# Delta preparation begun in the former round, and an attention value product with the turned probabilities as weights

**Profile.** How to read it: one execution, slowest core, us unless ns; L and a number is a source line. 1 busy time by engine, 2 the same in 40 slices (tenths; PEclk the granted TensorE clock), 3 DMA queues, 4 the chain that set the end, 5 groups by cost and what they waited for, 6 DMA issues and landing times.

```text
span 1842.4 us, 43166 instructions
## 1 busy us (share of the span) xinstructions
PE 1726.6 (94%) x18645; PEld 1226.6 (67%) x18645; DVE 1154.6 (63%) x2046; ACT 513.8 (28%) x928; POOL 42.3 (2%) x56
## 2 busy tenths in 40 slices
PE   6989888988999999999999999999789899999998
PEld 2444555454478888888844566665564688888887
DVE  3555474655767787778583556666557685566663
ACT  2533332454033222000023434443321333210001
POOL 0000000100100000000000000000000000000000
PEclk8999989999989999999989999999999899999999
DMA  8211001201735655343212111112204243322331
GB/s 312 86 48 48 25 16 31 92 1 47 228 92 160 183 153 168 115 125 104 77 33 62 46 35 41 41 41 63 95 4 137 62 123 91 92 84 77 92 91 69
DMA packets 212825, 160.61 MB, mean 87 GB/s; under 512 B 13081, under 2 KB 200092, under 8 KB 211485
## 3 DMA queue, kind: packets, MB, share of 16 engines
q1 hardware_dynamic: 201756, 115.91, 22.1%
q0 software_dynamic: 10880, 41.95, 6.7%
HBM read 155.73 MB, written 2.10 MB: 86 GB/s over the span
## 4 chain that ended last, share of the span: by engine, by line
PE 78%; DVE 12%; ACT 5%; DMA 3%; issue 2%; SPq 0%; DVEq 0%; ACTq 0%
PE PS L539 78%; DMA arena<-in_w_mod_dram 3%; DVE arena L1311 1%; ACT arena L2205 1%; DVE arena L1438 1%; ACT arena L2219 1%; ACT hT L1971 1%; DVE arena L1452 1%; DVE rs L1684 0%; DVE arena L1386 0%; DVE arena L1442 0%; DVE xT L1695 0%; ACT arena L2278 0%; ACT rs L1941 0%; ACT rs L1942 0%
## 5 line engine op out<-in xcount | busy, mean ns | idle before, releaser
L539 PE MATMUL PS<-arena 64*64 64x64 f32 (+5 forms) x12520 | 1069.3, 311 | 71.3 <-DVE arena L1452 19.5
L539 PEld LDWEIGHTS PS<-arena 64*64 64x64 f32 (+2 forms) x12520 | 759.6, 147 | 392.6 <-issue 213.4
L539 PE MATMUL PS<-hT,arena 128*128 128x256 f32 (+3 forms) x2720 | 562.3, 489 | 11.6 <-ACT hT L1971 7.3
L539 PEld LDWEIGHTS PS<-hT,arena 128*128 128x128 f32 (+2 forms) x2720 | 352.4, 169 | 143.8 <-issue 90.0
L1743 DVE TENSOR_TENSOR arena<-arena,PS 128x256 f32<-128x256 f32 x280 | 117.9, 421 | 133.8 <-PE PS L539 128.1
L2252 ACT ACTIVATE arena<-arena 128x256 f32<-128x256 f32 x128 | 53.3, 417 | 256.4 <-DVE arena L1743 256.1
L2233 ACT ACTIVATE arena<-PS 128x256 f32<-128x256 f32 x40 | 15.4, 385 | 350.0 <-PE PS L539 350.0
L1311 DVE SCALAR_TENSOR_TENSOR arena<-arena,cond 128x256 f32<-128x256 f32 x192 | 93.1, 485 | 6.9
L1710 DVE TENSOR_TENSOR arena<-arena 128x512 f32<-128x512 f32 x64 | 44.3, 692 | 80.9 <-PE PS L539 79.4
L539 PEld LDWEIGHTS PS<-cst,arena 64*64 64x64 f32 (+2 forms) x2752 | 63.1, 134 | 11.8 <-issue 9.9
L539 PE MATMUL PS<-cst,arena 64*64 64x64 f32 (+2 forms) x2752 | 67.9, 218 | 2.6 <-issue 1.4
(11 more groups left out here) (262 smaller groups left out, 1228.5 us busy)
## 6 DMA issues: line engine op xcount, KB each, us to landing
arena<-in_w_mod_dram POOLq DMA_DIRECT2D x40, 1024.0 KB, 7.2
arena<-in_w_up_dram SPq DMA_DIRECT2D x128, 256.0 KB, 4.7
arena<-in_w_down_dram SPq DMA_DIRECT2D x128, 256.0 KB, 3.6
arena<-in_w_in_dram SPq DMA_DIRECT2D x19, 512.0 KB, 5.0
arena<-in_w_mod_dram SPq DMA_DIRECT2D x8, 1024.0 KB, 16.9
arena<-in_w_out_dram SPq DMA_DIRECT2D x4, 1024.0 KB, 6.7
arena<-in_rwkv_w_r_dram SPq DMA_DIRECT2D x8, 512.0 KB, 4.1
arena<-in_rwkv_w_k_dram SPq DMA_DIRECT2D x8, 512.0 KB, 5.7
```

Source lines behind the costliest of these rows:

```text
L539: return pe.matmul(o, l, r, start=first, stop=last)
```

**Old kernel.**

| what | value |
|---|---|
| time, median of 3 runs (lowest to highest) | 1842.06 us (1837.92 to 1846.89) |
| time of the profiled execution / its span | 1844.17 us / 1842.4 us |
| granted PE clock, mean | 0.971 |
| busy: PE, DVE, ACT | 1726.6 us (94%), 1154.6 us (63%), 513.8 us (28%) |
| chain that ended last, by engine | PE 78%, DVE 12%, ACT 5%, DMA 3%, issue 2% |
| 404 to 442 us (attention): PE, DVE, ACT busy | 33.44, 26.77, 22.71 of 38 us |
| 206 to 260 us (delta rule): PE, DVE, ACT busy | 53.12, 26.40, 19.07 of 54 us |

**Reference program.**

```python
def gdn_mla_mixer(...):
    q, k, v, z, a, b, dq, dkv, k_rope = split_columns(h @ w_in, IN_SPLITS)
    q, k, v = split(silu(causal_depthwise_conv(concat([q, k, v]), conv_w)))
    q, k = l2_normalize(q), l2_normalize(k)          # per head
    beta = sigmoid(b)
    g = -exp(a_log) * softplus(a + dt_bias)
    o = chunked_gated_delta_rule(q, k, v, g, beta)   # per chunk: a triangular inverse; across chunks: a state
    o_gdn = rms_norm(o) * gdn_gain * silu(z)
    ...                                              # qm, km, vm from the latents, normed and rotated
    o_mla = causal_block_attention(qm, km, vm)       # softmax(q k^T / sqrt(96)) v, causal
    return concat([o_gdn, o_mla]) @ w_out
```

**Change tried.** DVE starts pair m+3's decay differences, and the convolution and SiLU of its q and k, at the end of round m's second half (`gdn_ahead`), and ACT does its taps, decay exponentials, tanh and squares there; the first half keeps v, the gate and what follows, one step per slot (`AHEAD_PREPS`). The scaled q goes straight into its matmul operand, without a copy. In attention the division moves behind the value product: unnormalised probabilities are turned and used as weights with the values moving, so the output has tokens on the partitions; DVE divides it for two heads in one instruction, and PE turns it back by four transposes. One of the three copies of turned probabilities goes from ACT to DVE. Two tiles of the output projection are begun, for seven of their eight parts, around the last value product.

```diff
-SUM_SLOTS = {False: [7], True: [3, 5, 6, 7]}
+SUM_SLOTS = {False: [4], True: [3, 5, 6, 7]}
...
+AHEAD_PREPS = [1] * 5 + [0] + [1] * 8
...
             def scores(h):
                 pe.wait_ge(k_ready, h + 1)
                 if h >= 2:
-                    pe.wait_ge(pT_ready, 3 * (h - 1))
+                    pe.wait_ge(pT_ready, 2 * (h - 1))
+                    pe.wait_ge(pT_halved, h - 1)
...
             def turn_prob(h):
-                pe.wait_ge(prob_ready, h + 1)
+                pe.wait_ge(exp_ready, 3 * h + 3)
...
             def values(h):
                 a, p = h % 2, h // 2
-                pe.wait_ge(pT_ready, 3 * h + 3)
+                pe.wait_ge(pT_ready, 2 * h + 2)
+                pe.wait_ge(pT_halved, h + 1)
                 if a == 0 and p >= 2:
                     pe.wait_ge(o_ready, p - 1)
                 if h == 0:
                     pe.wait_ge(rq_ln, 2)
-                for kt in range(TT):
-                    m = mm(PS[a * C:(a + 1) * C, 5 if p % 2 else 2, kt * P:S], vall[:, kt, h],
-                           probT[h % 2][:, turn_at(kt):turn_at(kt) + S - kt * P], kt == 0, kt == TT - 1)
+                for n, t in enumerate(TILES):
+                    for kt in range(t + 1):
+                        at = turn_at(kt) + (t - kt) * P
+                        m = mm(PS[:, 5 if p % 2 else 2, n * P + a * C:n * P + (a + 1) * C], probT[h % 2][:, at:at + P],
+                               vall[:, kt, h], kt == 0, kt == t)
+                m.then_inc(o_out, 1)
+
+            def turn_values(p):
+                pe.wait_ge(otok_ready, p + 1)
+                for n, t in enumerate(TILES):
+                    m = pe.transpose(PS[:, 5 if p % 2 else 2, t * P:(t + 1) * P], rs[:, p % 2, n * P:(n + 1) * P], ident)
                 m.then_inc(o_out, 1)
 
             pe.wait_ge(q_taken, 7)
...
-            values(7)
-            pe.wait_ge(o_ready, 4)
+                if h >= 2 and h % 2 == 0:
+                    turn_values(h // 2 - 1)
 
...
 
+            def begun_tile(t, ks):
+
+                for k in ks:
+                    if k >= 4:
...
+                        pe.wait_ge(o_ready, k - 3)
+                    m = mm(PS[:, t, :], wrings[0][:, 0, k, t * P:(t + 1) * P], mix0[:, k], k == 0, k == KT - 1)
+                return m
+
+            pe.wait_ge(w_landed[0], 16)
+            pe.wait_ge(tile_taken, 2)
+            begun_tile(0, range(KT - 1))
+            values(7)
+            begun_tile(1, range(KT - 1))
+            turn_values(3)
+
             def stream(name, src, wring, idx, after):
 
...
                     pe.wait_ge(w_landed[slot], ((b + c) // 2 + 1) * 16)
                     for mt in range(2):
                         t = 2 * c + mt
+                        if c == 0:
+                            begun_tile(t, range(KT - 1, KT)).then_inc(tile_out, 1)
+                            continue
                         pe.wait_ge(tile_taken, t0 + t + 1)
                         tile(t % 4, src, True, True, 0, slot, mt, None, wring).then_inc(tile_out, 1)
...
-                preps = PREPS[rw] if m + 2 < count else [2] * 14 if rw else LATE_PREPS[m]
+                preps = (PREPS[rw] if rw or m == -2 else AHEAD_PREPS) if m + 2 < count else [2] * 14 if rw else LATE_PREPS[m]
...
                 for m in range(-2, count):
                     first_half(m, base, rw, count, prepare, settle, afterwards)
                     second_half(m, base, rw, count, centre)
+                    if not rw and m + 3 < count:
+                        for _ in gdn_ahead(m + 3):
+                            pass
...
+            def convolved(i, j, x):
+                dve.wait_ge(tap_ready, i * 3 + j + 1)
+                w = [t2T[:, tap * 12 + j * 4 + i:tap * 12 + j * 4 + i + 1] for tap in range(4)]
+                for tap in range(1, 3):
+                    do(stt(x, cb[:, j, tap:tap + S], w[tap], x, ALU.mult, ALU.add))
+                    yield
+                do.tell(stt(x, cb[:, j, 3:3 + S], w[3], x, ALU.mult, ALU.add), proj_vec, i * 3 + j + 1)
+                yield
+
+            def activated(i, j, x, t):
+                dve.wait_ge(d_in, i * 3 + j + 1)
+                do.tell(silu(x, t), lat_taken, i * 3 + j + 1)
+
+            def gate_activated(i):
+                dve.wait_ge(proj_act, i * 5 + 5)
+                do(silu(zf[(i + 1) % 3], th))
+
+            def decays(i):
+                g = Grow[:, i]
+                do(dve.tensor_copy(glast, chunks(g)[:, :, C - 1]))
+                do(tt(chunks(S1), chunks(g), gate_cols_all[:, 0, :, i].unsqueeze(2).broadcast_to([P, NCH, C]), ALU.subtract))
+                yield
+                do(ts(S1, S1, 0.0, None, ALU.min))
+                do.tell(tt(chunks(S2), glast.unsqueeze(2).broadcast_to([P, NCH, C]), chunks(g), ALU.subtract),
+                        d_exp, i + 1)
+                yield
+
+            def gdn_ahead(i):
+                if i == 1:
+                    dve.wait_ge(gates_ready, 2)
+                yield from decays(i)
+                yield from convolved(i, 0, qf)
+                yield from convolved(i, 1, kf)
+                activated(i, 0, qf, sq[:, 0])
+                activated(i, 1, kf, sq[:, 1])
...
-                yield
+                    yield from decays(0)
+                else:
+                    yield from convolved(i, 2, vf)
+                    gate_activated(i)
+                    yield
+                    activated(i, 2, vf, S3)
+                    yield
 
                 dve.wait_ge(head_rs, i * 2 + 2)
                 do.tell(tt(kf, kf, rs[:, 1], ALU.mult), fm_ready, i * 3 + 1)
                 yield
-                do(stt(qf, qf, float(C) ** -0.5, rs[:, 0], ALU.mult, ALU.mult))
+                do(stt(R1[:, :, 1], chunks(qf), float(C) ** -0.5, chunks(rs[:, 0]), ALU.mult, ALU.mult))
                 yield
                 dve.wait_ge(gates_ready, n + 2)
                 do.tell(tt(tmp, kf, S2, ALU.mult), fm_ready, i * 3 + 2)
                 yield
-                do(dve.tensor_copy(R1[:, :, 1], chunks(qf)))
-                yield
-                do(tt(RT, qf, Gp, ALU.mult))
+                do(tt(chunks(RT), R1[:, :, 1], chunks(Gp), ALU.mult))
...
-                col = 0
-                for g, tiles in GROUPS:
-                    dve.wait_ge(exp_ready, 3 * h + g + 1)
-                    n = len(tiles)
-                    do(dve.reciprocal(rden[:, col:col + n], den[:, col:col + n]))
-                    for k, t in enumerate(tiles):
-                        x = pr[:, prob_at(t):prob_at(t) + (t + 1) * P]
-                        ins = ts(x, x, rden[:, col + k:col + k + 1], None, ALU.mult)
-                        if t == TT - 1:
-                            do.tell(ins, prob_ready, h + 1)
-                        else:
-                            do(ins)
-                    col += n
+
+            def inverted(h):
+                dve.wait_ge(exp_ready, 3 * h + 3)
+                do(dve.reciprocal(soft[:, h % 2, 3], soft[:, h % 2, 2]))
+
+            def copy_half_turned(h):
+                if h >= 2:
+                    dve.wait_ge(o_out, h - 1 + (h - 2) // 2)
+                dve.wait_ge(pT_out, 3 * h + 2)
+                do.tell(dve.tensor_copy(probT[h % 2][:, 512:1024], PS[:, SETS[h % 2][0], :]), pT_halved, h + 1)
+
+            def divided(p):
+                dve.wait_ge(o_out, 3 * p + 2)
+                by = soft[:, :, 3].rearrange("p a n -> p n a").unsqueeze(3).broadcast_to([P, TT, 2, C])
+                do.tell(tt(rs[:, p % 2].rearrange("p (n a d) -> p n a d", n=TT, a=2),
+                           PS[:, 5 if p % 2 else 2, :].rearrange("p (n a d) -> p n a d", n=TT, a=2), by, ALU.mult),
+                        otok_ready, p + 1)
 
             def take_values(p):
-                dve.wait_ge(o_out, 2 * p + 2)
+                dve.wait_ge(o_out, 3 * p + 3)
                 do.tell(dve.tensor_copy(mix0[:, 4 + p], PS[:, 5 if p % 2 else 2, :]), o_ready, p + 1)
 
-            softmax(0)
-            for h in range(1, 8):
-                softmax(h)
-                if h < 5:
-                    scaled(h + 3)
-                if h == 2:
-                    row_scales(1)
+            maxima(0)
+            maxima(1)
+            scaled(4)
+            for h in range(8):
                 if h >= 3 and h % 2:
                     take_values((h - 3) // 2)
+                copy_half_turned(h)
+                if h >= 2 and h % 2 == 0:
+                    divided(h // 2 - 1)
+                inverted(h)
+                if h < 6:
+                    maxima(h + 2)
+                if h == 0:
+                    row_scales(1)
+                if h < 3:
+                    scaled(h + 5)
+            divided(3)
             take_values(3)
...
                     if not rw and m + 3 < count:
+                        if m == 0:
+                            settle(0)
                         gdn_tap(m + 3, 0)
                         gdn_tap(m + 3, 1)
```

(84 more changed lines are left out.)

**After the run.** Change in run time: -0.82%.

| | before | after |
|---|---|---|
| time, median of 6 runs (lowest to highest) | 1840.84 us (1837.92 to 1846.89) | 1827.90 us (1825.50 to 1828.66) |
| ratio after to before, 95% interval | | 0.9918 (0.9902 to 0.9934) |
| span of the profiled execution | 1842.4 us | 1825.8 us |
| busy PE, DVE, ACT | 1726.6, 1154.6, 513.8 us | 1723.9, 1146.6, 508.8 us |

The change makes the kernel 12.9 us faster by the medians, 0.8%. The two profiled spans differ by 16.6 us; single executions of either kernel scatter by some microseconds, so the trace is used for where the time went, and the medians for how much it is.

What follows compares the result with a forecast made beforehand. Chains between engines, not PE's work, were taken to bound delta rounds and attention; 17 us there, 11 us in attention and 4 us at the projection summed to 32 us, 1810 us, put at 1813 us after seam losses; range 1796 to 1832 us.

Steps and rivals of the forecast that it cites:

- this term: Delta rounds of layer 0: work moved from first to second half of three rounds comes back, 17 us in sum.
- the 8 us counted for the round up to 206 us: Delta round ending at 206 us: DVE sets the first half's end, so moved work returns nearly whole, about 8 us.
- the 7 us for the last round with its tail: Delta rounds' tail at 260 us, where PE has 3.00 us of work in 11 us: 7 us come back.
- the remaining round, counted with 2 us: Third delta round, where PE is full: little comes back, 2 us.
- DVE sets the end of the first halves: Delta rounds' first halves: DVE is the limit while PE waits; about 8 us of its work moves in three rounds.
- Some loss to new work at the end of the second halves: Seams of the delta rounds: DVE's and ACT's new work costs some of the gain, 1813 us instead of 1810 us.
- The way to slower that the forecast named: Work begun ahead delays DVE's inverse steps some 6 us in three rounds; PE limits attention; about 1855 us; slower: chance 0.04.
- its other half: Attention, in the way to slower: ten weight loads per head make PE the limit.
- the forecast counted 15 us: Attention and projection start: about 11 us over eight heads, and about 4 us from two tiles begun earlier.
- No engine full: Attention: a head takes 7.33 us with no engine full; some 6 us expected, about 11 us over eight heads.
- The first two projection tiles take 7.15 us.: End of attention: two tiles take 7.15 us behind the last copy; begun earlier, they give back about 4 us.

Runs made afterwards that it cites:

- the delta half: Kernel before with only the delta rounds' part of the change (preparation begun in the former round); alone 1827.01 us beside 1843.55 us, ratio 0.9906.
- The attention half: Kernel before with only turned probabilities as weights, division behind the product and two projection tiles begun early; alone 1844.29 us beside 1843.55 us, ratio 1.0009.

**Why the prediction was right, and where it was not.**

The forecast was 1813 us, 1796 to 1832 us, faster; measured were 1827.9 us, a gain of 12.9 us where some 28 us were forecast. The direction was right; half of the sum did not come.

**What made the kernel faster: the delta half.** With it alone the kernel took 1827.0 us beside 1843.6 us, ratio 0.9906 (0.9880 to 0.9932), which is the whole gain. The forecast gave it 17 us; in the trace of the whole change attention starts 14.3 us earlier relative to the first prepared pair (289.5 to 275.2 us). So the sum of this term was nearly right, but partly by luck, for its parts were not: of the 8 us counted for the round up to 206 us 8.1 came, of the 7 us for the last round with its tail 3.0, and in the remaining round, counted with 2 us, 3.9.

**Its mechanism was only half right.** The forecast said that DVE sets the end of the first halves and that the work taken from there comes back nearly whole. But with the moved convolution and SiLU cut to a third of their time in the kernel before, attention started only 3.4 us earlier and the kernel took 1837.9 us beside 1845.0 us: in the early slots, where that work stood, PE has nearly as much to do itself (13.8 us of a stretch that went from 17.8 to 15.7 us). The rest came from the late slots, in which the decay differences and then, three to a slot, the scalings behind the head sums and a copy stood, with DVE busy 12.62 of 15 us and, in the tail, 9.36 of 11 us while PE waited. Moving the early part ahead lets head sums and scalings begin in earlier slots, and the decay differences and the copy are gone from the tail: it shrinks from 11 to 7.8 us. With the move kept but the head sums and scalings put back into the late slots, the kernel gained 0.36% instead of 0.94%. The first half of the round up to 206 us shows the same in steps: 38.8 us before, 37.3 us with the early work cut, 34.8 us with the move and the rest late, 31.0 us with the whole delta half. How the gain of the kernel divides between the moved work and the spread of the rest is not settled beyond that (4 to 10 us for the spread).

**The seam.** Some loss to new work at the end of the second halves was forecast. It shows in one place, where ACT is busy 9.95 of 12 us with the work begun ahead and copies PE's bank late: PE waits 1.27 us for it, 0.59 us before, so some 0.7 us are lost. The way to slower that the forecast named, 6 us in each of three rounds, did not come; its other half, that PE becomes the limit of attention, did, but with heads that are shorter than before.

**The attention half gave nothing; the forecast counted 15 us.** With it alone the kernel took 1844.3 us beside 1843.6 us, ratio 1.0009 (0.9999 to 1.0020). Three steps failed.
- "No engine full", so 11 us over eight heads. A head went from 7.33 to 6.6 us, some 6 us over eight heads by this, not further: PE then is busy without a gap (12.00 of 12 us from 404 to 416 us), because the value product takes PE as long as before (2.3 and 2.2 us) and turning the outputs back is new. The trace of before had said so: PE was busy 33.44 of 38 us in attention, by an estimate from these some 6.4 us of each head's 7.33 us, and the change takes next to nothing off PE.
- "The first two projection tiles take 7.15 us." The 16 records are one tile: each of its eight products leaves two records. The pieces begun early were thus 28 records of 0.43 us, 12 us of PE's work; half of it belongs to the second tile and was put ahead of the end of the first. PE ended its last tile 7.5 us earlier after the first exponential (118.4 to 110.9 us), but the first tile came only 1.4 us earlier (69.5 to 68.1 us).
- The forecast let the end of PE's tiles set the stage. Behind the first finished tile hangs a chain of DVE's sums over modulation blocks and their transfers, 51.5 us before and 51.8 us after. Before, PE ended only 2.6 us ahead of the norm, so both limits lay together and the chain could not be told from PE's work by its length. After, PE waits for it, 5.0 us in one wait. With the last six blocks fetched at an eighth of their bytes, the stretch from tile to norm fell to 45.3 us in the changed kernel and stayed at 51.3 us in the kernel before. That is where most of the attention half's time went: with it alone PE ended its tiles 9.1 us earlier, and the norm came 3.2 us earlier. Why these 3.2 us are missing at the end stays open. Its trace loses them in the unchanged work behind the norm, which takes 917.4 to 922.6 us in the four kernels with the attention half and 916.5 to 919.4 us in the five without it. With no tile begun early the first tile came 3.3 us sooner and the kernel was not slower (ratio 0.9902), so the early tiles brought nothing here.

**What to carry to other kernels.**

Before counting what a stage saves, look for what hangs on its first result: here a chain of transfers starts with the first tile, so finishing all tiles sooner is worth little while the first is held back by work put ahead of it. Before counting on a shorter chain between engines, take the busy time of the busiest one in it: here PE's own work left less than 1 us of a head to be gained. Where a waiting engine is fed by slots, the steps in the last slots are the costly ones; a step in an early slot may be as good as hidden, and is worth moving only if that lets the later ones come forward. When records of an operation are counted, check against the code how many records one operation leaves.

**What the runs showed of the hardware that was not expected.**

A float32 product leaves two pairs of weight load and matmul, and exchanging weights and moving data does not make it cheaper when the weights become wider. With the turned probabilities as weights and 64 value columns moving, the timeline of after has (22 records hold one head's product, ten products of two records each, and the begin of the next scores):

```profile
397.30 2.54 PEld L541 LDWEIGHTS PS<-arena 128*128 128x128 f32 x22
397.40 2.62 PE L541 MATMUL PS<-arena 128*128 128x64 f32 x22
```

2.54 us over 22 loads are 0.115 us for each, and the chain of waits shows 2.19 us for one head's 20 records: the 128 weight columns of each load set the pace, not the 64 columns that move. These would take some 0.06 us a record, by an estimate from the 7.15 us in which a projection tile's 16 records of 512 columns pass. Before, with 64 values as weights and up to 512 probabilities moving, the loads of one head's product begin at 408.37 us and those of the next scores at 410.70 us, 2.33 us later:

```profile
408.37 0.19 PEld L539 LDWEIGHTS PS<-arena 128*64 128x64 f32 x2 [0.17 <-issue]
...
410.70 0.30 PEld L539 LDWEIGHTS PS<-arena 128*128 128x128 f32 x2 [0.21 <-issue]
```

The Trainium skill's page "TensorE: Matmul & The Clock Gate", section "LDWEIGHTS (loading the stationary operand)", has the time of a load grow with the number of weight columns alone, at columns/1.2 ns, by which an estimate for 128 columns is 107 ns; the measured 0.115 us agrees to within a tenth.

PE's clock made the same tile take two different times. Without the early tiles PE is busy 0.70 of the 2 us from 429 to 431 us, at the end of attention, and the tile behind takes 8.85 us at a mean granted clock of 0.81, between the levels of 1.2 and 2.4 GHz; from 433 to 435 us it is 0.50, the lower level. The same tile took 7.15 us at 1.00 in the kernel before, where the clock was lower ahead of it (0.85 from 440 to 445 us, 0.81 from 445 to 450 us). That the wait brought the clock down is argued from this order in time; no run shows it by itself.
